# The index of the separate V gathers, made by ScalarE behind the row's weight in place of VectorE

## The chip, the cores and the metric

The kernel runs on one core of a Trainium2 chip. The metric is device time in microseconds (us) for one launch, the median of three runs. TensorE is called PE in the profile, VectorE DVE, ScalarE ACT, GpSimd POOL and SyncE SP.

## The reference, cut to what matters

Two transformer blocks run one after the other on 256 tokens of width 1024. The change lies in the last part of the second block, a feed-forward layer in which every token picks 16 of 16,384 experts for each of 8 heads:

```python
best, pos = lax.top_k(cand, K)                       # K = 16, 8 heads
idx = jnp.take_along_axis(cand_idx, pos, axis=-1)
g = jax.nn.softmax(best, axis=-1)
u = expert_u[idx]                                    # rows of 1024 floats
v = expert_v[idx]
act = jax.nn.gelu(jnp.einsum('td,thkd->thk', xt, u))
return jnp.einsum('thk,thkd->td', (g * act), v)
```

An expert whose `gelu` comes out as 0 adds nothing to its token, whatever its `v`.

## The kernel before, in words

The layer is worked as 256 "rows". A row is one choice k of 16 in one group n of 16 (8 heads by 2 blocks of 128 tokens); it covers 128 tokens, one per partition. The rows are called i = 16n + k, and their data pass through eight slots, s = i % 8.

Slots 1, 4 and 7 (`JOINT`) and the last eight rows are "joint": one indirect DMA fetches U and V of each token's expert side by side from `expert_uv`, 8 KB a token. The other 155 rows are "separate": one indirect DMA fetches U (4 KB a token), and a later one fetches V, with an index of its own, `idx_v`. That index is the expert's number where the token's weight is not 0, and the number plus 2^20 (`NO_ROW`) where it is 0. The gather leaves out every index above its bound, so a token of weight 0 moves no V.

A row's steps:

- POOL issues the gather of U, or of both (`row`, L665, L668, L672). For a separate slot it first waits for the dot of row i-8, for a joint one for PE's use of row i-8.
- DVE multiplies U with the token's activations and sums (`row_dot`, L2596).
- ACT makes `gelu` of the dot (L1762) and the weight `wts` (L1767).
- DVE makes `idx_v` of the separate rows (`pick_row`): L2605 compares the weight with 0 and multiplies by `NO_ROW`, L2610 adds the expert's number.
- POOL issues the V gather (`row_v`, L682), six rows late: behind `row(i)` in its queue comes `row_v(i - 6)`. It waits for `idx_v` and for PE's use of the slot's former row.
- ACT spreads the weight on a diagonal (`spread_weight`, L1754), at row i for a joint row and at row i + 7 for a separate one. PE multiplies the diagonal with V and adds up in PSUM (L1288, in the loop of the last groups L1331).

Each engine takes its instructions in the order in which they are written. DVE's order in the loop is `row_dot(i)`, then `pick_row(i-1)`, then one part of the top-16 search of a later group (`top_part`, L2477 to L2548), at times the softmax's end (L2585, L2589). ACT's order is `gelu`, weight and diagonals of row i, then copies of PSUM for later queries and scores, and once in each group an `Exp` (L1747) between two table loads. The expert numbers of group n stand in `idx[:, n % 3]`, written by DVE at L2548.

Of the kernel before, what the change touches and what calls it, by code (L numbers as in the profile page):

```python
# [23 lines left out]
P = 128  # L24
# [18 lines left out]
EXPK = 16  # L43
# [5 lines left out]
SLOTS = 8  # L49
# [5 lines left out]
NO_ROW = float(1 << 20)  # L55
# [9 lines left out]
ALU = mybir.AluOpType  # L65
ACT = mybir.ActivationFunctionType
# [132 lines left out]
def two_blocks(nc, wstream, x_t, mem_t, cols, const, head_gains, c_rows, positions, w_krope, w_uq, w_ukv,  # L199
               w_rg, w_ig, sub_keys, w_ada, expert_u, expert_v, out):  # L200
    with ExitStack() as ctx:
        def sb(name, shape, dt=F32):
            return ctx.enter_context(nc.sbuf_tensor(name, shape, dt))
# [6 lines left out]
        def sem(name):  # L210
            return ctx.enter_context(nc.semaphore(name))
# [119 lines left out]
        small = tk[:, 1024:1536]  # L331
# [2 lines left out]
        pk_i = sb("pk_i", [P, 112], U32)  # L334
        idx = sb("idx", [P, 3, EXPK], U32)
        idx_v = sb("idx_v", [P, SLOTS], U32)
        no_row = sb("no_row", [P, SLOTS])
        dot = sb("dot", [P, 2, EXPK])
        gel = sb("gel", [P, 8])
        wts = sb("wts", [P, 8])  # L340
# [12 lines left out]
        def colv(name, c=0):  # L353
# [59 lines left out]
        idx_ready, best_ready, gexp_ready, prob_ready, dot_ready, gelu_ready, w_ready = (  # L413
            sem("idx_ready"), sem("best_ready"), sem("gexp_ready"), sem("prob_ready"), sem("dot_ready"), sem("gelu_ready"),
            sem("w_ready"))
# [2 lines left out]
        rows_joined, joined_beside = [sem(f"rows_joined{k}") for k in range(UNDER_WAY)], sem("joined_beside")  # L418
        row_landed = [sem(f"row_landed{k}") for k in range(SLOTS)]
        v_landed = [row_landed[k] if k in JOINT else sem(f"v_landed{k}") for k in range(SLOTS)]  # L420
        tokens_marked, rows_picked = sem("tokens_marked"), sem("rows_picked")
        h2_ready = sem("h2_ready")
        diag_ready, row_used = sem("diag_ready"), sem("row_used")
        half_summed = sem("half_summed")
# [71 lines left out]
        def separate(rows):  # L496

            return rows // SLOTS * (SLOTS - len(JOINT)) + sum(k not in JOINT for k in range(rows % SLOTS))

        def joint(i):  # L500
            return i % SLOTS in JOINT or i >= LAST_FROM
# [13 lines left out]
        def spread_at(i):  # L515

            return [r for r in (i, i + 1 - SLOTS) if r >= 0 and joint(r) == (r == i)]
# [849 lines left out]
        def _(act):  # L1367
# [242 lines left out]
            for c in range(KC):  # L1610
                act.wait_ge(x_updated, due(x_updated))
                act.activation(XGH[:, c, 0:T], X[:, c, :], ACT.Copy, scale=gsf[:, c:c + 1]).then_inc(xh_ready, 1)
                if c % 2 == 0:
# [4 lines left out]
                           bias=EPS, scale=1.0 / D).then_inc(root, 1)  # L1618
# [19 lines left out]
            for c in range(KC):  # L1638
# [3 lines left out]
                               bias=colv("conv_b", c))  # L1642
# [107 lines left out]
            def spread_weight(i):  # L1750
                if SLOTS <= i < LAST_FROM:
# [2 lines left out]
                act.activation(diagonal(i), ident, ACT.Copy,  # L1754
                               scale=wts[:, i % 8:i % 8 + 1]).then_inc(diag_ready, 1)

            def weight(i):
                n, k = i // EXPK, i % EXPK
                s = i % 8
                act.wait_ge(dot_ready, i + 1)  # L1760
                b = n // (GROUPS // NB)
                act.activation(gel[:, s:s + 1], dot[:, n % 2, k:k + 1], ACT.Gelu_apprx_tanh,  # L1762
                               scale=token_rms[:, 0, b:b + 1]).then_inc(gelu_ready, 1)
                if k == 0:
                    act.wait_ge(prob_ready, n + 1)
                act.wait_ge(gelu_ready, i + 1)
                act.activation(wts[:, s:s + 1], gel[:, s:s + 1], ACT.Copy, scale=prob[:, n % 2, k:k + 1]).then_inc(w_ready, 1)  # L1767
                for r in spread_at(i):
                    spread_weight(r)

# [42 lines left out]
        def _(ve):  # L1813
# [704 lines left out]
            def decode(n, q, ks, wide=16):  # L2518
                pos = pk_i[:, 32:48][:, ks]
                row_col = lambda t: t.rearrange("p (q k) -> p q k", q=2)[:, :, ks]  # L2520
                pairs = lambda t, p: t[:, p * T:(p + 1) * T].rearrange("p (k i) -> p k i", k=16)[:, ks, 0:wide]
                m = ks.stop - ks.start
                ve.wait_ge(topk_step, own(topk_step))
                if q == 0:
                    ve.tensor_scalar(pk_i[:, 48:64][:, ks], pos, wide.bit_length() - 1, None,
                                     ALU.logical_shift_right).then_inc(topk_step, one(topk_step))
                    ve.tensor_scalar(pk_i[:, 64:80][:, ks], pos, wide - 1, None, ALU.bitwise_and).then_inc(topk_step, one(topk_step))
                elif q == 1:
                    ve.tensor_copy(row_col(small[:, 64:96]), row_col(pk_i[:, 48:80])).then_inc(topk_step, one(topk_step))
                elif q == 2:  # L2530
                    for p in range(2):
                        ve.tensor_tensor(pairs(EQ, p), small[:, 64 + 16 * p:80 + 16 * p][:, ks].unsqueeze(2).to_broadcast([P, m, wide]),
                                         iota16[:, 0:wide].unsqueeze(1).to_broadcast([P, m, wide]),
                                         ALU.is_equal).then_inc(topk_step, one(topk_step))
                elif q == 3:
                    for p in range(2):
                        ve.tensor_tensor(pairs(PROD, p), pairs(EQ, p),
                                         small[:, 32 + 16 * p:32 + 16 * p + wide].unsqueeze(1).to_broadcast([P, m, wide]),
                                         ALU.mult).then_inc(topk_step, one(topk_step))
                elif q == 4:  # L2540
                    ve.tensor_reduce(row_col(small[:, 96:128]),
                                     PROD.rearrange("p (q k i) -> p q k i", q=2, k=16)[:, :, ks, 0:wide], AXX,
                                     ALU.add).then_inc(topk_step, one(topk_step))
                    ve.wait_ge(topk_step, own(topk_step))
                    ve.scalar_tensor_tensor(small[:, 128:144][:, ks], small[:, 96:112][:, ks], float(NKEYS),
                                            small[:, 112:128][:, ks], ALU.mult, ALU.add).then_inc(topk_step, one(topk_step))
                else:
                    ve.tensor_copy(idx[:, n % 3, ks], small[:, 128:144][:, ks]).then_inc(idx_ready, 1)  # L2548

            def first_eight():  # L2550
# [45 lines left out]
                ve.tensor_tensor_reduce(row, row, H2N[n // 8], 1.0, 0.0, ALU.mult, ALU.add,  # L2596
                                        dot[:, n % 2, k:k + 1]).then_inc(dot_ready, 1)

            def pick_row(i):

                n, k, s = i // EXPK, i % EXPK, i % SLOTS
                if joint(i):
                    return
                ve.wait_ge(w_ready, i + 1)
                ve.tensor_scalar(no_row[:, s:s + 1], wts[:, s:s + 1], 0.0, NO_ROW, ALU.is_equal,  # L2605
                                 ALU.mult).then_inc(tokens_marked, 1)
                if i >= SLOTS:
                    ve.wait_ge(v_landed[s], 16 * (i // SLOTS))
                ve.wait_ge(tokens_marked, separate(i + 1))
                ve.tensor_tensor(idx_v[:, s:s + 1], no_row[:, s:s + 1], idx[:, n % 3, k:k + 1],  # L2610
                                 ALU.add).then_inc(rows_picked, 1)

            def gated_sum(b, half=slice(0, 2)):
                cols = slice(half.start * 512, half.stop * 512)
                tmp = soft[:, 0:4 * T][:, cols]
# [10 lines left out]
            for n in range(GROUPS):  # L2626
                if n == 0:
                    probabilities(0)
                if n % 8 == 0:
                    ve.wait_ge(h2_ready, 2 * (n // 8 + 1))  # L2630
                for k in range(EXPK):
                    row_dot(n * EXPK + k)
                    if n or k:
                        pick_row(n * EXPK + k - 1)
                    if n == 0 and k == 0:
                        for q in range(6):
                            decode(0, q, slice(8, EXPK))
                    if n == 0 and 3 <= k < 9:
                        if k == 3:
                            ve.wait_ge(took["act"], QUERIES_FROM + 3)  # L2640
                        for q in range(3 * (k - 3), min(3 * (k - 2), EXPK)):
                            top_part(1, q)
                    if k >= TOPS_FROM and n + 2 < GROUPS:
                        if n < 6 and k == TOPS_FROM:
                            ve.wait_ge(took["act"], SCORES_FROM + 3 * (n + 3))
                        top_part(n + 2, k - TOPS_FROM)
                    elif 0 < n < GROUPS - 1 and k < TOPS_FROM:
                        top_part(n + 1, k + EXPK - TOPS_FROM)
                    if n == 1 and k < KC:
                        ve.tensor_scalar(DGATE[:, k * P:(k + 1) * P], ident, mod[:, 40 + k:41 + k], None,  # L2650
                                         ALU.mult).then_inc(g2diag, one(g2diag))
                    if k == (6 if n else 14) and n + 1 < GROUPS:
                        probabilities(n + 1)
                    if n == 9 and k == 8:
                        ve.wait_ge(took["act"], FINAL_TAKEN)
                        ve.wait_ge(row_used, weighed_by[last_weighed[0]])
                        gated_sum(0)
# [122 lines left out]
```

## Time and profile before

| | |
|---|---|
| median of three runs | 1459.49 us (1459.19 to 1463.06) |
| profiled execution | 1462.89 us, its span 1461.3 us |
| busy, whole span | PE 94%, DVE 79%, ACT 54%, POOL 34% |
| the layer of the change | from about 865 us to the end |

The profile shows one execution. Busy time is what an engine's instructions took. An idle stretch is put down to the instruction or transfer that ended it ("<-"). The DMA share is the mean busy share of the core's 16 DMA engines, and can read a little above 1.

### The profile page before, as it was taken

Reading aid. Unit: us, or ns where it says so; the run is one execution under the profiler, and the core shown is the slowest. Engines: PE = TensorE matmul, PEld = TensorE weight load, DVE = VectorE, ACT = ScalarE, POOL = GpSimd, SP = SyncE. Lnnn points to the kernel's source line nnn. Section 1 sums busy time; section 2 is a strip of 40 time slices with the busy share of each in tenths; the row PEclk is TensorE's granted clock in tenths of the full one; section 3 lists DMA queues with packets and bytes.
Section 4 is the critical chain, followed back from the end, with each engine's and each line's share of the span. In section 5 each row is a group of like instructions: output and inputs, shape, how many; then the busy total and the mean of one; then the engine's idle time right before and its main releaser. Section 6 shows DMA issues by size and latency. Waiting matters only on the chain.

```text
span 1461.3 us, 25909 instructions
## 1 busy us (share of the span) xinstructions
PE 1375.1 (94%) x8512; PEld 1067.1 (73%) x8512; DVE 1149.6 (79%) x2772; ACT 786.8 (54%) x1768; POOL 498.5 (34%) x600
## 2 busy tenths in 40 slices
PE   9999999999999999999999999988999998888878
PEld 9898999999989999999898995444454433333333
DVE  7777788878877787678799779788878778778764
ACT  6656544456566444457786534455555554555443
POOL 1111011110110111010111025767767666767672
PEclk9999999999999999999999999999999999999999
DMA  9999999999999999999999959999999999999997
GB/s 370 339 339 343 363 403 390 396 384 350 329 352 336 387 403 390 386 391 344 324 357 334 354 179 365 394 407 400 407 400 410 400 408 409 391 394 411 404 409 307
DMA packets 141598, 542.73 MB, mean 371 GB/s; under 512 B 22654, under 2 KB 22798, under 8 KB 128064
## 3 DMA queue, kind: packets, MB, share of 16 engines
q0 software_dynamic: 101904, 396.41, 72.4%
q1 hardware_dynamic: 38880, 141.92, 25.7%
q10 hardware_dynamic: 720, 3.24, 0.6%
q8 instruction: 47, 0.77, 0.2%
q14 instruction: 47, 0.39, 0.1%
HBM read 576.08 MB, written 135.27 MB: 487 GB/s over the span
## 4 chain that ended last, share of the span: by engine, by line
PE 45%; DMA 26%; DVE 14%; issue 5%; ACT 5%; POOL 4%; POOLq 0%; DVEq 0%; ACTq 0%; SPq 0%
DMA attn<-expert_uv,idx 8%; PE PS L740 8%; PE PS L757 8%; PE PS L748 8%; DMA late<-expert_uv,idx 7%; DMA ada<-w_ada 7%; PE PS L1288 4%; PE PS L788 3%; PE PS L891 3%; DVE attn L2596 3%; DMA attn<-expert_u,idx 2%; DVE late L2596 2%; DMA ring<-wstream 2%; POOL attn L682 2%; PE PS L1000 2%
## 5 line engine op out<-in xcount | busy, mean ns | idle before, releaser
L1398 ACT ACTIVATE early_splits<-ring 128x1024 fp32r<-128x1024 f32 x166 | 175.0, 1056 | 120.2 <-PE PS L748 77.3
L1856 DVE TENSOR_TENSOR early_splits<-ring,early_splits 128x1024 fp32r<-128x1024 f32 x166 | 202.3, 1220 | 31.5 <-ACT early_splits L1398 31.3
L1762 ACT ACTIVATE gel<-dot,token_rms 128x1 f32<-128x1 f32 x256 | 75.2, 294 | 255.1 <-DVE dot L2596 253.5
L2596 DVE CUSTOM_DVE_ANT_0 late<-late,PS 128x1024 f32<-128x1024 f32 x125 | 151.7, 1214 | 61.7 <-DMA late<-expert_uv,idx 61.4
L2596 DVE CUSTOM_DVE_ANT_0 attn<-attn,PS 128x1024 f32<-128x1024 f32 x125 | 151.8, 1215 | 31.6 <-DMA attn<-expert_uv,idx 25.4
L1288 PE MATMUL PS<-late,wrg 128*128 128x512 f32 x284 | 133.4, 598 | 19.4 <-ACT wrg L1754 18.9
L1288 PE MATMUL PS<-attn,wrg 128*128 128x512 f32 x288 | 133.6, 595 | 6.5 <-ACT wrg L1754 5.7
L1331 PE MATMUL PS<-late,wrg 128*128 128x512 f32 x208 | 104.6, 629 | 32.1 <-ACT wrg L1754 32.1
L672 POOL DMA_INDIRECT attn<-expert_u,idx x93 | 87.7, 943 | 99.2 <-DVE idx L2548 70.5
L682 POOL DMA_INDIRECT attn<-expert_v,idx_v x93 | 93.1, 1001 | 72.7 <-DVE idx_v L2610 27.1
L1288 PEld LDWEIGHTS PS<-late,wrg 128*128 128x128 f32 x284 | 51.2, 190 | 87.7 <-issue 87.3
L608 POOL DMA_DIRECT2D expert_uv<-expert_v x49 | 27.0, 550 | 232.5 <-DMA expert_uv<-expert_u 219.8
L1331 PEld LDWEIGHTS PS<-late,wrg 128*128 128x128 f32 x208 | 38.5, 194 | 91.7 <-ACT wrg L1754 52.7
L1331 PE MATMUL PS<-attn,wrg 128*128 128x512 f32 x208 | 97.2, 601 | 8.3 <-ACT wrg L1754 8.3
L1288 PEld LDWEIGHTS PS<-attn,wrg 128*128 128x128 f32 x288 | 52.4, 190 | 67.6 <-issue 67.6
L1000 PE MATMUL PS<-product_split,early_splits 128*128 128x256 f32 x344 | 97.4, 283 | 3.3 <-DVE early_splits L1856 3.3
L1398 ACT ACTIVATE late_split<-ring 128x1024 fp32r<-128x1024 f32 x65 | 68.5, 1054 | 54.7 <-PE PS L748 35.6
L1004 PE MATMUL PS<-product_split,early_splits 128*128 128x256 f32 x344 | 97.2, 283 | 0.0
L1005 PE MATMUL PS<-product_split,early_splits 128*128 128x256 f32 x344 | 96.9, 282 | 0.0
L608 POOL DMA_DIRECT2D expert_uv<-expert_u x49 | 27.0, 551 | 204.8 <-DMA expert_uv<-expert_v 203.9
L1754 ACT ACTIVATE wrg<-con,wts 128x128 f32<-128x128 f32 x248 | 88.7, 392 | 9.1 <-ACT wts L1767 0.8
L1856 DVE TENSOR_TENSOR late_split<-ring,late_split 128x1024 fp32r<-128x1024 f32 x65 | 79.2, 1219 | 9.8 <-ACT late_split L1398 9.4
(467 smaller groups left out, 3365.7 us busy)
## 6 DMA issues: line engine op xcount, KB each, us to landing
ring<-wstream SPq DMA_DIRECT2D x256, 512.0 KB, 9.6
expert_uv<-expert_u POOLq DMA_DIRECT2D x64, 1024.0 KB, 14.3
expert_uv<-expert_v POOLq DMA_DIRECT2D x64, 1024.0 KB, 16.1
ada<-w_ada POOLq DMA_DIRECT2D x32, 512.0 KB, 11.9
late<-w_ada POOLq DMA_DIRECT2D x16, 512.0 KB, 14.8
late<-wstream SPq DMA_DIRECT2D x4, 512.0 KB, 10.2
attn<-expert_u,idx POOLq DMA_INDIRECT x93, 8.5
attn<-expert_v,idx_v POOLq DMA_INDIRECT x93, 7.6
```

Source lines behind the costliest of these rows:

```text
L682: gp.indirect_dma_start(UV[s][:, D:2 * D], None, expert_v, bass.IndirectOffsetOnAxis(ap=idx_v[:, s:s + 1], axis=0), bounds_check=NKEYS * N ...
L740: mm = pe.matmul(out, hi_of(u)[:, k * P:(k + 1) * P], xl[:, k, :], start=False, stop=last and k == KC - 1)
L748: mm = pe.matmul(out, hi_of(u)[:, k * P:(k + 1) * P], xh[:, k, :], start=(k == 0), stop=False)
L757: mm = pe.matmul(out, lo_of(u)[:, k * P:(k + 1) * P], xh[:, k, :], start=False, stop=fine_first and k == KC - 1)
L1000: mm = pe.matmul(out_o, whi, FH[:, par, :], start=first and o % 2 == 0, stop=False, skip_group_check=True)
L1004: pe.matmul(out_o, wlo, FH[:, par, :], start=False, stop=False, skip_group_check=True)
L1005: mm = pe.matmul(out_o, whi, FL[:, par, :], start=False, stop=last, skip_group_check=True)
L1288: mm = pe.matmul(PS[:, 2 * b + g, :], diagonal(r), place(r)[:, D + g * 512:D + (g + 1) * 512], start=r == first_weighed[b], stop=r == last ...
L1331: mm = pe.matmul(PS[:, 2 * (first // (8 * EXPK)) + g, :], DIAG[:, m, :], UV[m][:, D + g * 512:D + (g + 1) * 512], start=False, stop=False, ...
L1398: act.activation(hi_of(u), raw(u), ACT.Copy).then_inc(hi_ready, 1)
L1856: ve.tensor_tensor(lo_of(u), raw(u), hi_of(u).bitcast(F32), ALU.subtract).then_inc(units_begun, 1)
L2596: ve.tensor_tensor_reduce(row, row, H2N[n // 8], 1.0, 0.0, ALU.mult, ALU.add, dot[:, n % 2, k:k + 1]).then_inc(dot_ready, 1)
```

## The change

The two DVE instructions and the tile `no_row` go. ACT takes the step over, directly behind the weight of a separate row and ahead of the diagonals: `Sign` of the weight, `Square` of that (1 where the weight isn't 0), and an `Identity` with scale -2^20 and the bias `far`, which is the expert's number plus 2^20. DVE makes `far` once for each group, ahead of `idx`. The waits for the slot's former V gather, for the group's numbers and for its own two steps go to ACT as well.

```diff
-        no_row = sb("no_row", [P, SLOTS])
+        row_sign = sb("row_sign", [P, SLOTS])
+        far = sb("far", [P, 3, EXPK])
...
+            def pick_row(i):
+
+                n, k, s = i // EXPK, i % EXPK, i % SLOTS
+                mark = row_sign[:, s:s + 1]
+                act.wait_ge(w_ready, i + 1)
+                act.activation(mark, wts[:, s:s + 1], ACT.Sign).then_inc(rows_signed, 1)
+                act.wait_ge(rows_signed, separate(i + 1))
+                act.activation(mark, mark, ACT.Square).then_inc(rows_marked, 1)
+                if i >= SLOTS:
+                    act.wait_ge(v_landed[s], 16 * (i // SLOTS))
+                if k == 0 or i == SLOTS or i == 0:
+                    act.wait_ge(idx_ready, n + (1 if i == 0 else 2))
+                act.wait_ge(rows_marked, separate(i + 1))
+                act.activation(idx_v[:, s:s + 1], mark, ACT.Identity, scale=-NO_ROW,
+                               bias=far[:, n % 3, k:k + 1]).then_inc(rows_picked, 1)
...
                 act.activation(wts[:, s:s + 1], gel[:, s:s + 1], ACT.Copy, scale=prob[:, n % 2, k:k + 1]).then_inc(w_ready, 1)
+                if not joint(i):
+                    pick_row(i)
                 for r in spread_at(i):
                     spread_weight(r)
...
                 else:
+                    ve.tensor_scalar(far[:, n % 3, ks], small[:, 128:144][:, ks], NO_ROW, None, ALU.add)
                     ve.tensor_copy(idx[:, n % 3, ks], small[:, 128:144][:, ks]).then_inc(idx_ready, 1)
...
-            def pick_row(i):
-
-                n, k, s = i // EXPK, i % EXPK, i % SLOTS
-                if joint(i):
-                    return
-                ve.wait_ge(w_ready, i + 1)
-                ve.tensor_scalar(no_row[:, s:s + 1], wts[:, s:s + 1], 0.0, NO_ROW, ALU.is_equal,
-                                 ALU.mult).then_inc(tokens_marked, 1)
-                if i >= SLOTS:
-                    ve.wait_ge(v_landed[s], 16 * (i // SLOTS))
-                ve.wait_ge(tokens_marked, separate(i + 1))
-                ve.tensor_tensor(idx_v[:, s:s + 1], no_row[:, s:s + 1], idx[:, n % 3, k:k + 1],
-                                 ALU.add).then_inc(rows_picked, 1)
...
                     row_dot(n * EXPK + k)
-                    if n or k:
-                        pick_row(n * EXPK + k - 1)
```

## Rows read from the trace of the kernel before

**Rows 1.** Windows: us, busy (x) of PE, PEld, DVE, ACT, POOL; PE clock, DMA share, GB/s
```profile
865.00:890.00 25.00, 22.11 (x168) 19.66 (x168) 22.48 (x90) 9.68 (x31) 14.67 (x17) 1.00 0.94 359
890.00:920.00 30.00, 29.22 (x110) 16.15 (x109) 24.83 (x82) 18.92 (x50) 19.02 (x21) 1.00 0.94 337
920.00:1440.00 520.00, 455.51 (x1244) 207.98 (x1244) 409.81 (x1270) 261.27 (x776) 362.49 (x375) 0.99 1.02 405
1290.00:1300.00 10.00, 9.16 (x21) 3.54 (x20) 8.05 (x33) 4.16 (x15) 7.56 (x9) 1.00 0.97 355
1330.00:1340.00 10.00, 9.28 (x22) 3.90 (x22) 8.10 (x29) 4.25 (x15) 7.10 (x8) 1.00 1.02 411
```

**Rows 2.** Chain that ended last, near the layer's start: start, us, what
```profile
878.80 0.16 DVE no_row L2605
878.99 0.16 DVE idx_v L2610
...
887.53 0.16 DVE idx_v L2610
```

**Rows 3.** Waits from 865 us on: us in total, times, longest
```profile
ACT gel L1762 <- DVE dot L2596: 253.5, 207, 3.5
DVE late L2596 <- DMA late<-expert_uv,idx: 61.4, 47, 2.8
POOL attn L682 <- DVE idx_v L2610: 27.1, 16, 3.0
POOL attn L682 <- PE PS L1331: 12.8, 12, 2.9
POOL attn L682 <- PE PS L1288: 10.2, 7, 2.5
POOL late L682 <- PE PS L1288: 3.3, 3, 1.3
```

**Rows 4.** Groups of instructions from 865 us on: busy us, mean ns | idle before
```profile
L1754 ACT ACTIVATE wrg<-con,wts 128x128 f32<-128x128 f32 x248 | 88.7, 392 | 9.1 <-ACT wts L1767 0.8
L1767 ACT ACTIVATE wts<-gel,prob 128x1 f32<-128x1 f32 x256 | 75.5, 295 | 9.3
L1762 ACT ACTIVATE gel<-dot,token_rms 128x1 f32<-128x1 f32 x256 | 75.2, 294 | 255.1 <-DVE dot L2596 253.5
L2610 DVE TENSOR_TENSOR idx_v<-no_row,idx 128x1 uint32<-128x1 f32 x155 | 24.9, 161 | 15.8
L2605 DVE TENSOR_SCALAR no_row<-wts 128x1 f32<-128x1 f32 x155 | 23.0, 148 | 5.1 <-ACT wts L1767 4.8
L1747 ACT ACT_TABLE_LOAD x15 | 19.2, 1283 | 0.3
L2548 DVE CAST idx<-SQ 128x16 uint32<-128x16 f32 x15 | 2.7, 182 | 0.0
```

**Rows 5.** Line L1384, ScalarE on one column without a pointer operand
```profile
L1384 ACT ACTIVATE spare<-col x13: 202/203/204, 30.4 to 871.2; 128x1 f32<-128x1 f32 x13
```

**Rows 6.** Timeline near 1288 us: start, us, instruction [idle before]
```profile
1286.31 0.29 ACT L1767 ACTIVATE wts<-gel,prob 128x1 f32<-128x1 f32 x1
...
1288.80 0.16 DVE L2610 TENSOR_TENSOR idx_v<-no_row,idx 128x1 uint32<-128x1 f32 x1
...
1289.45 1.00 POOL L682 DMA_INDIRECT attn<-expert_v,idx_v  x1 [2.60 <-DVE idx_v L2610]
```

**Rows 7.** Timeline near 1136 us
```profile
1135.67 0.29 ACT L1767 ACTIVATE wts<-gel,prob 128x1 f32<-128x1 f32 x1
...
1136.26 0.16 DVE L2610 TENSOR_TENSOR idx_v<-no_row,idx 128x1 uint32<-128x1 f32 x1
```

**Rows 8.** Timeline of ScalarE near 702 us: a Gelu (L1409) and a Square (L1672)
```profile
702.33 1.28 ACT L1409 ACT_TABLE_LOAD   x1
703.63 0.38 ACT L1409 ACTIVATE late<-PS 128x256 f32<-128x256 f32 x1
703.91 0.84 ACT L1672 ACTIVATE soft<-mid 128x768 f32<-128x768 f32 x1
```

More of the change, by code:

```diff
@@ L420, in two_blocks @@
         v_landed = [row_landed[k] if k in JOINT else sem(f"v_landed{k}") for k in range(SLOTS)]
-        tokens_marked, rows_picked = sem("tokens_marked"), sem("rows_picked")
+        rows_signed, rows_marked, rows_picked = sem("rows_signed"), sem("rows_marked"), sem("rows_picked")
         h2_ready = sem("h2_ready")
```

## The prediction, made before the changed kernel ran

> **What bounds the kernel now.** I read the windows first, because a share over the whole span mixes stages. The changed lines run only in the expert layer, from 865 us on. In its long middle, 920 to 1440 us, the DMA engines are busy at a share of 1.02 and move 405 GB/s; an undisturbed 10 us there reads 411 GB/s [rows 1]. In the same stretch DVE is busy 409.81 of 520 us and ACT 261.27. So the layer is a closed ring of eight slots whose slowest station is the DMA engines. An engine's time counts only where it lets the DMA run dry, and what can be won is what the rate falls short of 411.
>
> That shortfall is 520 x (1 - 405/411) = 7.6 us in the middle. It isn't even: one 10 us stretch reads 355 [rows 1], which alone is 10 x (1 - 355/411) = 1.4 us. At 890 to 920 us it is 30 x (1 - 337/411) = 5.4 us, but there PE is busy 29.22 of 30 us and holds the ring, with DVE at 24.83. At 865 to 890 us DVE is busy 22.48 of 25 us [rows 1], and the chain that ended last goes through its picks [rows 2].
>
> The second view is the waits. What may starve the DMA is POOL standing in front of a V gather, since the next rows' gathers queue behind it. It waited 27.1 us, 16 times, for `idx_v` from DVE, and 12.8 + 10.2 + 3.3 = 26.3 us, 22 times, for PE to free a slot [rows 3]. The two are nearly equal, and the change moves them in opposite directions. That is the core of the argument. ACT waited 253.5 us for dots, so it has room; DVE waited 61.4 us for joint rows in one buffer alone, so on average it isn't the bound either [rows 3].
>
> **The change, part by part.** *Removed from DVE:* 155 picks, 24.9 + 23.0 us busy and 15.8 + 5.1 us idle in front of them [rows 4], at most 68.8 us, or 0.44 us each. In the middle that is DVE time inside a DMA-bound ring: DVE would then wait longer for landings. It is worth something where dots stood in a backlog: 68.8 / 256 = 0.27 us a row, so a dot behind two backed-up rows comes about 0.5 us earlier.
>
> *Added to DVE:* 17 additions for `far`. The nearest row is the cast of the same 16 columns beside it, 182 ns [rows 4]: 17 x 0.18 = 3 us over the layer, hidden under the same waits for landings, 3 us if that cover were gone. `idx` is made 0.2 us later, but a group or more ahead of use; I cost it at nothing.
>
> *Added to ACT:* 155 x three one-column instructions. The trace shows no `Sign` on ACT. Its nearest row is a one-column instruction without a pointer operand, 203 ns [rows 5]; `Square` is alike. The upper bound is the one-column form with a pointer, 294 to 295 ns [rows 4], and `Identity` has a pointer bias, so I take that for it. Busy time is thus 0.20 + 0.20 + 0.29 = 0.69 us, at most 0.89. Each instruction waits for the one before. `idx_v` on DVE had 15.8 / 155 = 0.10 us in front of it, with the same two waits [rows 4]; the weight behind `gelu`, with one, 9.3 / 256 = 0.04 [rows 4]. So the pick takes 0.69 + 0.04 + 0.04 + 0.10 = 0.87 us on ACT (0.7 to 1.1). Over the layer that is 155 x 0.87 = 135 us. ACT has it: 253.5 us of waiting for dots covers it [rows 3], and at (261.27 + some 140 x 0.87) / 520 = 74% it doesn't become the bound.
>
> *When the index is ready.* Before, a pick stood behind the next row's dot. Near 1288 us the weight ended at 1286.60 and `idx_v` at 1288.96, while POOL stood 2.60 us [rows 6]. ACT would have it at 1286.60 + 0.87 = 1287.47, 1.5 us earlier. Near 1136 us ACT itself was the late one, out of its table loads: the weight ended at 1135.96 and `idx_v` at 1136.42 [rows 7]. There ACT would be done at 1136.83, 0.4 us later. Of +1.5 and -0.4 I take the middle, 0.55 us earlier on each of the 16 waits: 8.8 of 27.1 us, a third.
>
> *What stands behind it on ACT.* The diagonals of the row come after the pick, and behind them PE, the slot and POOL. At five rows of eight they are 0.87 us later; against that stands the earlier dot, 0.5 us. So the 22 waits for PE grow by 0.37 us each, some 8 of 26.3 us, three tenths; by 0.87 each, 19 us, if the earlier dot is worth nothing.
>
> *The waits that move.* ACT now waits for the slot's former V gather. That gather was issued ahead of the U gathers of the rows in between, the last of which have had their dots by then; DVE's wait in the same place left only the 0.10 us above. I cost it at nothing; if the gather were late, the diagonals and the next `gelu` would queue behind it, at the cost of the lateness.
>
> *The sum.* Of the middle's 7.6 us I give half, 3.8, to each of the two waits, since they are equal in length. The index gives back a third, -1.3 us. PE's takes three tenths, +1.1 us. At the start the chain holds three picks on DVE, the first 878.80 to 879.15 and the last two about as long, less the end of the dot that they overlap [rows 2]: some 0.9 us, which go: -0.9. In all -1.1 us. The profiled execution took 1462.89 us, 1.6 more than its span and 3.4 more than the median of the runs; taken from it the sum gives 1461.8, and from the median, which I forecast, 1459.5 - 1.1 = 1458.4 us. What a measurement tells from no change is 0.3%, 4.4 us.
>
> **The rivals.**
>
> *DVE freed, the ring runs full.* If the picks behind dots are the reason for most dips, their whole half goes (3.8 us), the start gives 0.9, and half of the 5.4 us at 890 to 920 us comes back too, as DVE is busy 24.83 of 30 us there: -7.4 us, 1452.1. For it: the 2.60 us wait stands directly before the stretch that moved 355 GB/s [rows 1, 6]. Against it: PE's 29.22 of 30 us, and that most waits of POOL leave the middle's rate at 405. It needs the diagonals not to become later. I give it 0.25.
>
> *The diagonals come late, slower.* Once a group ACT leaves the rows for two table loads of 1.28 us each and an `Exp` [rows 4]. It then catches up. Per row it now needs 0.29 + 0.29 + 0.39 = 0.98 us [rows 4], afterwards 0.98 + 0.87 x 5/8 = 1.52; the 256 rows take from 865 to 1440 us, one every 2.2 us, so the catch-up slows from 1.2 to 0.7 us a row, and some five rows in each group have late diagonals instead of three. If the 0.87 us reaches the DMA at half of the 15 turns, that is +6.5 us, 1466; at all of them +13 us, 1472.5. It decides from the point at which POOL stands longer than the DMA queue holds work, as before 1290 us. For it: 22 waits for PE already. Against: ACT's 253.5 us of waiting. The Trainium skill's page "ScalarE: Activation LUTs", section "Rules for kernel authors", speaks for this rival: it gives additions and multiplications to VectorE, not ScalarE. The trace agrees as to the single step (0.69 us against 0.31 busy), but which engine has room isn't in that rule. I give it 0.21.
>
> *The change doesn't do what it says.* If `Sign` needed another table than `gelu`, each separate row would pay two loads of 1.28 us: 0.98 + 5/8 x (0.87 + 2.57) = 3.1 us a row against 2.2, or 256 x 0.9 = +230 us, 1690. A `Square` between two `gelu` needs no load: one load stands before both and none between [rows 8]; for `Sign` no row shows it. The Trainium skill's page "ScalarE: Activation LUTs", section "Table sets: the hidden batching unit", says that cheap functions appear in every set, which would make it no load. I give 0.02 to this.
>
> **How the numbers follow.** Near balance, as forecast: 0.52. Faster, as in the first rival: 0.25. Slower: 0.21 and 0.02. The forecast's own spread is that of its two halves, -1.3 - 0.9 with no loss at PE to +2.7 with PE's full 0.87 (19/26.3 x 3.8) less the rest: about 1457 to 1460. The range reaches into both rivals, to 1452.5 below and 1466 above. Faster by over 0.3%: 0.25; within 0.3%: 0.52; slower: 0.23.
>
> **What would show it.** The three ACT instructions at 0.20, 0.20 and 0.29 us and no added table loads; POOL's waits for `idx_v` shorter, and ended by ACT; its waits for PE longer; DVE's waits for landings longer by most of the 68 us; ACT's for dots shorter by some 130; the middle's rate still 403 to 408 GB/s. The prediction is wrong if that rate moves by more than 1%, if PE's wait for diagonals grows several times over, or if the V gathers move another number of bytes.

## The result, and the profile after

| | before | after |
|---|---|---|
| median of five runs each | 1459.69 us (1459.19 to 1466.72) | 1477.44 us (1474.90 to 1482.73) |
| ratio, 95% interval | | 1.0121 (1.0100 to 1.0142): slower, +17.7 us |
| span of the profiled execution | 1461.3 us | 1475.8 us |
| mean granted clock of TensorE | 0.995 | 0.986 |

The time lies far above the forecast of 1458.4 us and above the range's end of 1466. The line numbers moved: V gather L683, weigh L1289 and L1332, diagonal L1755, `Exp` L1748, pick L1763 to L1771, `gelu` L1779, weight L1784, `row_dot` L2616.

First the page's line on the transfers. Its packets and bytes are those of the kernel before (141598 and 542.73 MB), so the V gathers moved the same bytes:

```profile
DMA packets 141598, 542.73 MB, mean 368 GB/s; under 512 B 22654, under 2 KB 22798, under 8 KB 128064
```

The windows of after, as in [rows 1]: us, busy time and count of PE, PEld (PE's weight loads), DVE, ACT, POOL; PE clock, DMA share, GB/s.

```profile
865.00:890.00 25.00, 22.44 (x150) 18.07 (x149) 23.35 (x80) 15.62 (x55) 15.03 (x16) 1.00 0.98 374
890.00:920.00 30.00, 28.43 (x116) 16.30 (x115) 23.22 (x68) 24.94 (x78) 19.73 (x21) 1.00 0.97 366
920.00:1440.00 520.00, 446.26 (x1197) 205.85 (x1196) 369.05 (x971) 341.28 (x1163) 351.04 (x365) 0.97 0.99 390
```

The start became better: 374 instead of 359 GB/s and 366 instead of 337 are worth 25 x (374/359 - 1) + 30 x (366/337 - 1) = 3.6 us. The loss is in the middle: 390 instead of 405 GB/s is 520 x (1 - 390/405) = 19.3 us. The difference, 15.7 us, is about the 14.5 us between the spans. ACT is busy 341.28 of 520 us there, 66%.

The new instructions, groups of after from 865 us on: count, busy us, mean ns, idle before.

```profile
L1763 ACT ACTIVATE row_sign<-wts 128x1 f32<-128x1 f32 x155 | 31.4, 203 | 4.9
L1765 ACT ACTIVATE row_sign<-row_sign 128x1 f32<-128x1 f32 x155 | 31.5, 203 | 4.9
L1771 ACT ACTIVATE idx_v<-row_sign,far 128x1 uint32<-128x1 f32 x155 | 45.6, 294 | 15.0 <-ACT row_sign L1765 0.7
L1748 ACT ACT_TABLE_LOAD x15 | 19.2, 1283 | 0.3
L1779 ACT ACT_TABLE_LOAD x15 | 19.2, 1283 | 0.3
```

A pick takes (31.4 + 31.5 + 45.6 + 4.9 + 4.9 + 15.0) / 155 = 0.86 us on ACT, and there are no table loads beyond the two for each of the 15 `Exp`. So far all is as forecast. The waits of after from 865 us on, which answer to [rows 3] (us in total, times, longest):

```profile
ACT gel L1779 <- DVE dot L2616: 140.2, 130, 3.4
DVE late L2616 <- DMA late<-expert_uv,idx: 102.3, 60, 5.6
PE PS L1332 <- ACT wrg L1755: 44.6, 27, 3.3
PE PS L1289 <- ACT wrg L1755: 31.7, 25, 3.4
POOL attn L683 <- PE PS L1289: 29.5, 14, 6.2
POOL attn L683 <- PE PS L1332: 18.1, 8, 3.0
POOL attn L683 <- ACT idx_v L1771: 13.2, 6, 4.0
POOL late L683 <- ACT idx_v L1771: 11.1, 10, 1.4
POOL late L683 <- PE PS L1289: 2.4, 2, 1.3
```

POOL's waits for PE went from 26.3 to 29.5 + 18.1 + 2.4 = 50.0 us, in 24 instead of 22 times: hardly more of them, but up to 6.2 us long instead of 2.9. Its waits for `idx_v` hardly shrank, from 27.1 to 24.3 us. DVE, freed of the picks, only waits longer for landings. PE's own waits for a diagonal were, in the kernel before:

```profile
PE PS L1331 <- ACT wrg L1754: 40.3, 35, 2.3
PE PS L1288 <- ACT wrg L1754: 25.4, 24, 2.0
```

They went from 65.7 to 76.3 us, in 52 instead of 59 times, the longest from 2.3 to 3.4 us. So they didn't grow several times over; there are fewer and longer ones.

How one wait comes to 6.2 us is seen at the turn of a group near 1030 us, where ACT goes away for its table loads. The timeline of after, cut to what matters: start, us, engine, instruction [idle before <- what ended it].

```profile
1025.70 1.28 ACT L1748 ACT_TABLE_LOAD   x1
...
1027.51 1.28 ACT L1779 ACT_TABLE_LOAD   x1
...
1028.81 0.29 ACT L1779 ACTIVATE gel<-dot,token_rms 128x1 f32<-128x1 f32 x1
...
1029.46 0.20 ACT L1763 ACTIVATE row_sign<-wts 128x1 f32<-128x1 f32 x1
...
1031.18 0.69 ACT L1755 ACTIVATE wrg<-con,wts 128x128 f32<-128x128 f32 x2 [0.38 <-ACT wts L1784]
...
1031.72 3.75 PE L1289 MATMUL PS<-late,wrg 128*128 128x512 f32 x4 [3.38 <-ACT wrg L1755]
...
1035.27 2.93 PE L1240 MATMUL PS<-XN,ring 128*128 128x128 f32 x16
...
1038.24 0.28 ACT L1410 ACTIVATE latw<-PS 128x128 f32<-128x128 f32 x1 [3.34 <-PE PS L1240]
...
1040.78 1.00 POOL L683 DMA_INDIRECT attn<-expert_v,idx_v  x1 [6.17 <-PE PS L1289]
...
1049.29 1.22 DVE L2616 CUSTOM_DVE_ANT_0 late<-late,PS 128x1024 f32<-128x1024 f32 x1 [5.62 <-DMA late<-expert_uv,idx]
```

The same turn in the kernel before, timeline:

```profile
1024.76 1.28 ACT L1747 ACT_TABLE_LOAD   x1
...
1026.57 1.28 ACT L1762 ACT_TABLE_LOAD   x1
...
1027.86 0.29 ACT L1762 ACTIVATE gel<-dot,token_rms 128x1 f32<-128x1 f32 x1
...
1029.09 0.69 ACT L1754 ACTIVATE wrg<-con,wts 128x128 f32<-128x128 f32 x2
1029.63 1.96 PE L1288 MATMUL PS<-late,wrg 128*128 128x512 f32 x4 [1.40 <-ACT wrg L1754]
...
1031.42 1.95 PE L1239 MATMUL PS<-XN,ring 128*128 128x128 f32 x16
...
1033.41 0.28 ACT L1409 ACTIVATE latw<-PS 128x128 f32<-128x128 f32 x1 [0.20 <-PE PS L1239]
```

Between the second load's end and the diagonals ACT needs 1.2 us before and 2.4 after; it also left 0.94 us later. PE, which waits for that diagonal, stands 3.38 us instead of 1.40. Then the same four matmuls take 3.75 instead of 1.96 us, and the sixteen of a query 2.93 instead of 1.95. The windows of after, in stretches of 2 us, show why and what follows:

```profile
1028.00:1030.00 2.00, 0.34 (x1) 0.00 (x0) 1.80 (x5) 1.80 (x6) 1.66 (x2) 1.00 1.04 424
1030.00:1032.00 2.00, 0.28 (x1) 0.31 (x2) 2.00 (x5) 1.58 (x6) 0.93 (x1) 0.62 0.99 404
1032.00:1034.00 2.00, 2.00 (x3) 0.87 (x3) 1.70 (x7) 1.78 (x8) 1.39 (x3) 0.50 1.04 418
...
1038.00:1040.00 2.00, 2.00 (x7) 0.99 (x7) 1.66 (x6) 1.63 (x6) 0.00 (x0) 1.00 0.47 188
1040.00:1042.00 2.00, 2.00 (x6) 0.86 (x5) 1.72 (x7) 1.69 (x7) 1.00 (x1) 1.00 0.09 33
```

PE was busy 0.62 of 4 us, the granted clock fell to 0.50, the 1.2 GHz level, before the matmuls began, and the slots that PE frees came later still. POOL stood, and some 8 us behind PE's idle stretch the DMA engines ran dry, at 33 GB/s. Added up in windows of 1 us from 865 us on, the clock is at its lower level for 37.9 us in after, in ten stretches, of which eight begin 4 to 7 us behind the first table load of a turn; in before it is 12.7 us in four.

### The profile page after: what moved, and what is told of

It reads as the page before. It is cut to its first block, busy times and chain, and to the rows that moved or that the text cites. A ratio compares the mean times of both kernels' runs of the same rounds, so it can differ in the third digit from the quotient of the medians.

```text
span 1475.8 us, 26082 instructions
## 1 busy us (share of the span) xinstructions
PE 1382.5 (94%) x8512; PEld 1074.0 (73%) x8512; DVE 1119.7 (76%) x2479; ACT 884.8 (60%) x2233; POOL 498.7 (34%) x600
## 2 busy tenths in 40 slices
DMA packets 141598, 542.73 MB, mean 368 GB/s; under 512 B 22654, under 2 KB 22798, under 8 KB 128064
## 4 chain that ended last, share of the span: by engine, by line
PE 57%; DMA 16%; ACT 7%; DVE 7%; issue 6%; POOL 6%; POOLq 0%; ACTq 0%; DVEq 0%
DMA attn<-expert_u,idx 10%; PE PS L758 9%; PE PS L749 9%; PE PS L741 9%; PE PS L1289 3%; PE PS L789 3%; PE PS L1332 3%; PE PS L892 3%; PE PS L1001 2%; PE PS L1005 2%; PE PS L1006 2%; DMA attn<-expert_uv,idx 2%; PE PS L1240 2%; DMA ada<-w_ada 2%; DMA late<-expert_uv,idx 2%
## 5 line engine op out<-in xcount | busy, mean ns | idle before, releaser
L2616 DVE CUSTOM_DVE_ANT_0 late<-late,PS 128x1024 f32<-128x1024 f32 x125 | 152.0, 1216 | 103.0 <-DMA late<-expert_uv,idx 102.3
L2616 DVE CUSTOM_DVE_ANT_0 attn<-attn,PS 128x1024 f32<-128x1024 f32 x125 | 152.1, 1217 | 60.7 <-DMA attn<-expert_uv,idx 41.5
L1289 PE MATMUL PS<-late,wrg 128*128 128x512 f32 x284 | 136.8, 611 | 25.6 <-ACT wrg L1755 25.6
L1779 ACT ACTIVATE gel<-dot,token_rms 128x1 f32<-128x1 f32 x256 | 73.9, 289 | 140.6 <-DVE dot L2616 140.2
L1332 PE MATMUL PS<-late,wrg 128*128 128x512 f32 x208 | 106.2, 640 | 37.2 <-ACT wrg L1755 37.1
L1289 PE MATMUL PS<-attn,wrg 128*128 128x512 f32 x288 | 133.5, 595 | 6.7 <-ACT wrg L1755 6.1
L683 POOL DMA_INDIRECT attn<-expert_v,idx_v x93 | 93.1, 1001 | 83.9 <-PE PS L1289 29.5
L1289 PEld LDWEIGHTS PS<-late,wrg 128*128 128x128 f32 x284 | 52.0, 192 | 94.4 <-issue 94.3
L1332 PEld LDWEIGHTS PS<-late,wrg 128*128 128x128 f32 x208 | 39.3, 197 | 96.6 <-ACT wrg L1755 56.4
L1332 PE MATMUL PS<-attn,wrg 128*128 128x512 f32 x208 | 98.6, 611 | 7.5 <-ACT wrg L1755 7.5
L1289 PEld LDWEIGHTS PS<-attn,wrg 128*128 128x128 f32 x288 | 52.6, 191 | 67.5 <-issue 67.5
L609 POOL DMA_DIRECT2D expert_uv<-expert_u x49 | 27.1, 553 | 205.4 <-DMA expert_uv<-expert_v 204.4
L1755 ACT ACTIVATE wrg<-con,wts 128x128 f32<-128x128 f32 x248 | 88.8, 392 | 8.9 <-ACT wts L1784 0.4
L1875 DVE TENSOR_TENSOR late_split<-ring,late_split 128x1024 fp32r<-128x1024 f32 x65 | 79.3, 1219 | 11.2 <-ACT late_split L1399 11.0
```

Of the source, the lines that this page charges most:

```text
L683: gp.indirect_dma_start(UV[s][:, D:2 * D], None, expert_v, bass.IndirectOffsetOnAxis(ap=idx_v[:, s:s + 1], axis=0), bounds_check=NKEYS * N ...
L1289: mm = pe.matmul(PS[:, 2 * b + g, :], diagonal(r), place(r)[:, D + g * 512:D + (g + 1) * 512], start=r == first_weighed[b], stop=r == last ...
L1332: mm = pe.matmul(PS[:, 2 * (first // (8 * EXPK)) + g, :], DIAG[:, m, :], UV[m][:, D + g * 512:D + (g + 1) * 512], start=False, stop=False, ...
L1875: ve.tensor_tensor(lo_of(u), raw(u), hi_of(u).bitcast(F32), ALU.subtract).then_inc(units_begun, 1)
```

## The experiments

Each kernel is compared with the kernel before on the same chip; the rates are those of its profiled execution. A turn is the place in a group where `exp_best` stands, behind its third row: a table load, the `Exp` and a second table load. "Filled" means three added matmuls whose result nobody uses. The two halves of the middle, before and after:

```profile
920.00:1210.00 290.00, 263.91 (x831) 130.66 (x831) 233.66 (x739) 152.07 (x450) 203.03 (x211) 1.00 1.02 405
1210.00:1430.00 220.00, 182.58 (x395) 73.74 (x394) 171.61 (x523) 105.12 (x313) 153.72 (x160) 0.98 1.02 403
```

```profile
920.00:1210.00 290.00, 260.17 (x800) 129.56 (x799) 206.96 (x557) 192.17 (x656) 193.75 (x202) 0.98 0.99 387
1210.00:1430.00 220.00, 178.96 (x384) 73.42 (x382) 157.08 (x406) 143.79 (x488) 150.34 (x155) 0.96 1.00 393
```

| run | ratio to before, 95% interval | GB/s at 920 to 1210 / 1210 to 1430 us |
|---|---|---|
| before / after | 1 / 1.0121 | 405 / 403; 387 / 393 |
| e1 pick behind the diagonals | 1.0104 (1.0065 to 1.0142) | 392 / 389 |
| e2 three more on ACT, ahead | 1.0146 (1.0101 to 1.0191) | 385 / 394 |
| e3 three more on ACT, behind | 1.0096 (1.0050 to 1.0141) | 396 / 398 |
| e4 after, PE filled, groups 9 to 14 | 1.0065 (1.0027 to 1.0104) | 388 / 403 |
| e10 the same, away from the turn | 1.0125 (1.0089 to 1.0161) | 388 / 392 |
| e8 before, filled as e4 | 1.0010 (0.9994 to 1.0025) | 404 / 402 |
| e5 before without loads | 1.0028 (1.0013 to 1.0043) | 405 / 404 |
| e6 after without loads | 0.9978 (0.9956 to 1.0001) | 404 / 406 |
| e9 e6 with five plain copies | 1.0092 (1.0059 to 1.0125) | 398 / 399 |
| e7 picks around the turn on DVE | 0.9999 (0.9980 to 1.0019) | 406 / 403 |
| e13 after, filled, groups 1 to 7 | 1.0143 (1.0128 to 1.0158) | 383 / 393 |
| e14 after, both filled | 1.0105 (1.0075 to 1.0135) | 382 / 407 |
| e15 e13 away from the turn | 1.0131 (1.0116 to 1.0146) | 385 / 394 |
| e12 before with `Tanh` | 0.9908 (0.9878 to 0.9939) | 355 / 366 |
| e11 after with `Tanh` | 0.9832 (0.9802 to 0.9863) | 357 / 356 |

**Is it the order, or the work?** e1 moves the pick behind the diagonals:

```diff
-                if not joint(i):
-                    pick_row(i)
                 for r in spread_at(i):
                     spread_weight(r)
+                if not joint(i):
+                    pick_row(i)
```

> The changed kernel, with one thing moved: ScalarE spreads the diagonals of a row first and makes the V index of the row behind them. Theory A (the three instructions stand ahead of the diagonals, so TensorE starves after the table loads, its clock falls to the lower level, slots come free late and the DMA runs dry): most of the 18 us comes back, 1459 to 1466 us, and the mean granted clock rises from 0.986 to 0.992 or more. Rival B (ScalarE makes the index too late after the table loads, so POOL stands in front of the V gather): the index is now later still by 0.4 to 0.7 us, 1478 to 1485 us. Rival C (ScalarE has simply too much to do in all, so every gelu behind a pick is late, in whatever order): no change, 1474 to 1480 us.

e2 and e3 take the kernel before, with its picks on DVE, and give ACT three more instructions of the same forms whose result nobody reads, ahead of the diagonals or behind them:

```diff
+                if not joint(i):
+                    three_more(i)
                 for r in spread_at(i):
                     spread_weight(r)
```

> The kernel before, VectorE's picks and all, with three instructions of the same forms put on ScalarE between the weight and the diagonals of each separate row; their result goes to a tile that nobody reads. Theory A (late diagonals): as slow as the changed kernel, 1473 to 1482 us, though the index still comes from VectorE. Rival B (late index from ScalarE): no slower than before, 1458 to 1463 us. Rival C (too much work on ScalarE): 1473 to 1482 us, as theory A; the next kernel tells the two apart.

> The kernel before with the same three instructions on ScalarE, but behind the diagonals. The sum of ScalarE's work is that of the run with them ahead. Theory A (late diagonals): 1459 to 1466 us. Rival B: 1458 to 1463 us. Rival C (too much work on ScalarE in all): 1473 to 1482 us.

The order alone does nothing that can be measured: 1476.83 us. The added work alone makes the loss: 1483.61 us ahead and 1474.96 behind, with DVE's picks left as they were. So neither the way the index is made nor DVE sets the loss, but ACT's time. Behind the diagonals it costs somewhat less, though the two intervals overlap.

**Is it PE's idle stretch and the clock?** e4 puts three matmuls, whose result is overwritten, before the fifth row of groups 9 to 14, where PE waits for ACT; e10 puts them before the thirteenth, e8 does as e4 in the kernel before.

```diff
+FILL_AT, FILLS = 4, 3
...
+                        if k == FILL_AT:
+                            for _ in range(FILLS):
+                                pe.matmul(PS[:, 4, :], ident, con[:, 0:512], start=True, stop=True)
```

> The changed kernel; in six of the last seven groups TensorE does three matmuls of 512 columns, whose result nobody reads, in a PSUM bank that is free by then, ahead of row 4 of the group, which is where it stands idle for the diagonal that ScalarE's table loads delay. This adds about 16 us of TensorE work. If the fall of the clock behind the idle stretch is a part of the cause (theory A with the clock): the clock stays at its upper level in those groups, mean 0.990 or more, and the time falls in spite of the added work, 1468 to 1474 us. If lateness alone counts: the added work only costs, 1477 to 1485 us. Rivals B and C: the same, 1477 us or more.

> The control to the changed kernel with three idle matmuls ahead of row 4 of six late groups: the same matmuls ahead of row 12, half a group away from the table loads. Theory A with the clock (the matmuls help because they fill the idle stretch): here they don't, 1.2 to 1.8% above the kernel before, and the stretches at the lower clock stay. If any added TensorE work keeps the clock up: 0.5 to 0.8% above, as with row 4.

> The kernel before with the three matmuls whose result nobody reads ahead of row 4, in six of the last seven groups, as in the changed kernel with them. If the clock's fall costs the kernel before something too (three stretches of 3.4 us at the lower level before 1440 us): those stretches go and the time is the same or up to 4 us shorter, 1455 to 1460 us. If the work added costs more than the clock gives back: 1460 to 1466 us.

Windows of e4, whose groups 9 to 14 are nearly the second line:

```profile
920.00:1210.00 290.00, 259.22 (x814) 129.00 (x813) 207.72 (x561) 193.36 (x662) 194.42 (x202) 0.99 1.00 388
1210.00:1430.00 220.00, 192.61 (x427) 78.93 (x426) 161.13 (x415) 147.65 (x499) 153.55 (x160) 0.99 1.02 403
```

and the second line for e10:

```profile
1210.00:1430.00 220.00, 191.49 (x416) 79.78 (x414) 156.09 (x403) 143.29 (x485) 149.44 (x155) 0.96 1.00 392
```

The same PE work in the idle place brings the clock from 0.96 to 0.99 and the rate from after's 393 back to the 403 GB/s of before; away from that place it brings nothing. POOL's waits for PE's matmuls of this half (L1332 in after) go from 18.1 us to 12.9 in e4, where the kernel before had 12.8 [rows 3]. The kernel before gains nothing by the fill; PE stood shorter at its turns (1.40 us above). So in this half, where PE has room, the loss goes through PE's idle stretch and the low clock that comes with it: 17.1 us of low clock in after and e10, 3.4 in e4. The low clock by itself isn't the loss: the kernel before has 10.2 us of it here and moves 403 GB/s.

**Is it the turn?** e5 and e6 take the table loads away: a scaled copy stands for the `Exp` of groups 1 to 15, whose softmax is thus left out. The bytes stay the same. e9 puts ACT time back into e6 without a load: five plain copies, three ahead of the place and two behind it, 530 ns each.

```diff
-                act.activation(gexp[:, par, 0:EXPK], best2[:, par, :], ACT.Exp, bias=gexp[:, par, 17:18],
...
+                act.activation(gexp[:, par, 0:EXPK], best2[:, par, :], ACT.Copy,
                                scale=token_rms[:, 0, b:b + 1], accum_out=gexp[:, par, 16:17]).then_inc(gexp_ready, 1)
```

> The kernel before with the Exp of 15 groups replaced by a scaled copy of the same form, so that ScalarE's two table loads in each of those groups go; the softmax of these groups is left out. It is the base for the next run. The hole of about 3.1 us in ScalarE goes, and with it most idle time of TensorE and the stretches at the lower clock in the last groups (10 us in all before). Expected by each theory: somewhat faster than before, 1450 to 1458 us.

> The changed kernel with the same replacement (the softmax of 15 groups is left out, and the table loads with it). Theory D (the harm is done at the group turns: the hole of the table loads and the picks behind it add up, the backlog of rows drains slower, TensorE stands idle and its clock falls): without the hole the change costs little, within 4 us of the kernel before without the loads, and the clock is 0.994 or more. Rival C (three more instructions a row delay every row, with or without a hole): 10 us or more above it.

> The changed kernel without Exp and table loads (the softmax of 15 groups is left out, as before), with five plain copies of 128x400 on ScalarE around the place, 2.7 us in all, which nobody reads. Theory D (the length of the hole counts, not that it is a table load): the slowness comes back, 0.8 to 1.5% above the kernel before. If it was something about the table loads themselves: as without them, within 0.3% of the kernel before.

e7 leaves the change as it is except around the turn: the separate ones of rows 1 to 7 in each group from the second on (rows 2, 3, 5 and 6; row 2 stands directly ahead of the turn), 60 of 155 picks, are made on DVE again.

```diff
+        def near_turn(i):
+            return i >= EXPK and 1 <= i % EXPK < 8 and not joint(i)
...
-                if not joint(i):
+                if not joint(i) and not near_turn(i):
                     pick_row(i)
```

> The changed kernel, with the picks of the separate rows 1 to 7 of each group but the first (60 of 155, those that follow the table loads) made by VectorE as before, and the other 95 by ScalarE. Theory D (harm at the group turns): close to the kernel before, 1457 to 1464 us, with a clock of 0.992 or more. Rival C (each pick on ScalarE costs the same wherever it stands): 95/155 of the 18 us stays, 1469 to 1472 us.

Without ACT's absence the change is no loss, and even a gain beside e5, which has none either: 0.9978 / 1.0028 = 0.995, about 7 us by the ratios and 4.6 by the medians. The loads as such cost the kernel before nothing (e5 was to be faster and wasn't). Five plain copies, 5 x 0.53 = 2.65 us a turn, take that gain away and cost as much as the whole change nearly did: from 0.9978 to 1.0092. So it is the absence that counts, not that it is a table load; its length was not varied. And with 95 picks left on ACT away from the turns, e7 is as fast as before. Windows of e7:

```profile
920.00:1210.00 290.00, 265.55 (x832) 130.89 (x833) 224.33 (x650) 183.72 (x596) 203.77 (x211) 1.00 1.02 406
1210.00:1430.00 220.00, 179.64 (x390) 72.04 (x389) 163.44 (x453) 128.25 (x420) 152.31 (x159) 0.98 1.01 403
```

One rival is not tested apart: that ACT's work costs nothing up to some sum and then does, wherever it stands. From 920 to 1430 us ACT is busy 311.97 and 314.11 of 510 us in e7 and e6, without a loss, and 335.96, 338.11 and 341.45 in after, e9 and e2, with one; no run leaves the picks around the turns on ACT and moves others away. Against it stands e4, where ACT is busy 147.65 of 220 us from 1210 us on, more than the 143.79 of after, at 403 GB/s.

**Is the first half the same?** e4 left 388 GB/s at 920 to 1210 us. There the PSUM banks are in use, so the idle matmuls have zero weights and add into the running sum, before the fifth row of groups 1 to 7 (e13), in both halves (e14), or before the thirteenth row (e15).

```diff
+                if i % EXPK == 4 and EXPK <= i < 8 * EXPK:
+                    for _ in range(FILLS):
+                        pe.matmul(PS[:, 0, :], blank[:], con[:, 0:512], start=False, stop=False, skip_group_check=True)
```

> The changed kernel with three idle matmuls (zero weights, added into the running sum) before the fifth row of groups 1 to 7. The clock theory: the loss of the layer's first half is the same as in its second, PE idle at the turn and then at half clock; the rate from 920 to 1210 us rises from 387 to 398 GB/s or more, and the time falls by 6 to 9 us, to 1468 to 1471 us (ratio 1.006 to 1.008). The backlog theory: in this half ScalarE's own lateness sets the loss, the rate stays at 386 to 390 GB/s and the time at 1475 to 1479 us (1.011 to 1.013).

> The changed kernel filled in groups 1 to 7 and 9 to 14. The clock theory: both halves come back, 1460 to 1465 us (ratio 1.000 to 1.004), both rates at 400 GB/s or more. The backlog theory: as with the second half filled alone, 1469 to 1473 us (1.006 to 1.009), with 386 to 390 GB/s from 920 to 1210 us.

> The control: the same idle matmuls in groups 1 to 7 before the thirteenth row, away from the turn. Both theories: no gain, 1475 to 1481 us (ratio 1.011 to 1.014). If it gains as much as at the turn, what helps is not the idle place.

Windows of e13, the half and a dip in it:

```profile
920.00:1210.00 290.00, 272.01 (x846) 135.23 (x845) 206.65 (x559) 192.63 (x659) 191.99 (x200) 0.99 0.99 383
...
1082.00:1084.00 2.00, 2.00 (x9) 1.06 (x8) 1.54 (x5) 1.01 (x4) 1.46 (x2) 1.00 0.38 98
```

Here the fills gain nothing, at the turn as little as elsewhere, and e14, with both halves filled, is no faster than e4 with the second alone (1.0105 and 1.0065). In e13 PE is busy 272.01 of 290 us, and in the dip shown the DMA runs dry at full clock, with PE never idle. The kernel before had PE at 263.91 of 290 us here, 91%, against 182.58 of 220, 83%, in the second half: this half also makes queries and scores. So there is little room for a fill, whose three matmuls took 2.74 us each time, and little to make up lateness of ACT in.

In the profiled execution of after most of this half's loss lies in the three stretches of 36 us that hold its 13.7 us of low clock: from 992, 1028 and 1172 us they lose 4.4, 5.8 and 2.5 us against 410 GB/s, where those of before lose 0.8, 0.4 and 0.3. That is 11.2 of the 12.7 us by which the two kernels differ in this half. But a loss here doesn't need the low clock. The profiled execution of e3 has none of it in this half:

```profile
920.00:1210.00 290.00, 261.27 (x825) 129.41 (x823) 228.19 (x724) 197.64 (x676) 199.27 (x207) 1.00 1.01 396
```

It still falls 290 x (1 - 396/405) = 6.4 us behind before. And e4 and e10, which leave this half of after as it is, had 6.8 us of low clock instead of 13.7 and the same 388 GB/s. e13 loses as much as after with the clock at its lower level only from 1138 us on. So in this half ACT's lateness costs at full clock too; how the loss splits between that and the clock stays open.

**Without table loads, with a softmax.** e11 and e12 make the exponential of groups 1 to 15 as (1 + t) / (1 - t) with t = `Tanh` of half the argument, which needs no load between two `gelu`, and four small DVE instructions a group. Weights below some 1e-7 of the largest become exactly 0 (an estimate from the spacing of 32-bit floats near 1).

```diff
-                act.activation(gexp[:, par, 0:EXPK], best2[:, par, :], ACT.Exp, bias=gexp[:, par, 17:18],
-                               scale=token_rms[:, 0, b:b + 1], accum_out=gexp[:, par, 16:17]).then_inc(gexp_ready, 1)
...
+                act.activation(gexp[:, par, 0:EXPK], best2[:, par, :], ACT.Tanh, bias=gexp[:, par, 17:18],
+                               scale=token_half[:, b:b + 1]).then_inc(gexp_ready, 1)
```

> The changed kernel with the exponential of 15 groups worked out as (1 + t)/(1 - t), t the Tanh of half the argument, which needs no table load beside the gelu; the sum, one reciprocal and the product go to VectorE, four more small instructions a group. Theory D: no hole, so the change shows its gain: 0.1 to 0.6% under the kernel before. Rival C: 1% or more above it.

> The kernel before with the same Tanh in place of the Exp, to see what the table loads cost it: by the run without Exp and loads (ratio 1.0028) they cost it nothing, so within 0.3% of the kernel before. If they do cost it something: 0.3% or more under it.

The page's line on the transfers of e12:

```profile
DMA packets 141597, 512.93 MB, mean 356 GB/s; under 512 B 29934, under 2 KB 30078, under 8 KB 128064
```

and the first half's window of e11:

```profile
920.00:1210.00 290.00, 271.60 (x834) 132.96 (x833) 228.48 (x647) 187.39 (x686) 208.47 (x216) 0.99 0.97 357
```

e12 gained where no gain was expected. A weight of exactly 0 needs no row of V, and 29.8 MB less are gathered than before; as e5, without loads and with the bytes of before, gained nothing, that is the likely reason. The layer's balance is another one here: the rate is down to 357 GB/s while the DMA share still reads 0.97, and PE is busy 271.60 of 290 us. Which of the two holds the ring isn't shown. With the same bytes on both sides the change is worth 0.9832 / 0.9908 = 0.992, some 11 us, and e11 is with 1435.38 us the fastest kernel of the study.

## Why the prediction was wrong

- **What bounds the kernel:** right, and the reason for the result: the rate of the middle fell by 3.7% and the time followed. That the DMA runs dry where POOL stands was right too.
- **The price of the pick and of `Sign`:** right, 0.86 us for 0.87, and no further load. The wait for the slot's former V gather, which moved to ACT, was rightly put at nothing beyond 0.10 us: 15.0 / 155. The Trainium skill's page "ScalarE: Activation LUTs", section "Table sets: the hidden batching unit", has cheap functions in every set, without naming `Sign`; the trace agrees, with 155 `Sign` and only the 30 loads around the `Exp`. The rival of 1690 us fell.
- **The index earlier:** hardly. POOL's waits for it fell by 2.8 us, not by 8.8. The longest, 4.0 us, ends at 1186.70 us, behind the turn of 1173.83 us, where ACT itself is late.
- **What stands behind it on ACT:** this step failed. It gave each of 22 waits for PE 0.37 us, at most 0.87, and priced them by their share of the 7.6 us: +1.1 us. Measured were 23.7 us more, beyond the bound of 19, and the middle lost 19.3 us. By the prediction's own price the 23.7 us would be 23.7/26.3 x 3.8 = 3.4 us. The lateness isn't spread over the waits: at the turn shown it adds up over the rows that are caught up behind it, becomes idle time of PE, and that is followed by slow matmuls. At the end of the wait of 6.2 us that came of it the DMA ran at 33 GB/s, which a price by the sum of waits doesn't have.
- **Cover:** ACT's 253.5 us of waiting [rows 3] were taken as room, at 74% with the gaps between the steps; busy time alone is 66%. The room was there, but not behind the turn, where ACT stands in the way of PE with 1.2 us before and 2.4 after.
- **The start:** right in sign; 3.6 us came back instead of 0.9, as the rival with DVE freed had it (0.9 and half of 5.4).
- **The slower rival** had the place, the slower catch-up and the condition, "from the point at which POOL stands longer than the DMA queue holds work", but charged each turn only with the pick's 0.87 us. That it is the catch-up and not the diagonals' place behind the pick agrees with e1. Its 1466 to 1472.5 us were too small, and its chance of 0.21 too. No step of the prediction had TensorE's clock in it, though the row for the middle showed 0.99 [rows 1].
- **The rule on ScalarE** ("ScalarE: Activation LUTs", section "Rules for kernel authors", of the Trainium skill) ends on the side of the result, ratio 1.0121. What decides here isn't in it: by e6 and e11 the same step on ScalarE is a gain as soon as ScalarE doesn't go away once a group.

Shown are: ACT's added work as the cause (e2, e3), that it costs only with ACT's absence once a group (e6, e9) and, but for the rival of ACT's sum, only around it (e7), and in the second half PE's idle stretch with its low clock as the way (e4, e10). In the first half the low clock isn't needed for a loss (e3), and the way stays open.

## What to carry to other kernels

An engine's mean share says nothing on whether work can be moved to it: look for the place where it goes away, how long, and how much faster than its consumers it is while it catches up; here 66% busy was too much behind an absence of some 3 us. Idle time of an engine downstream can be lost twice, if slower work follows it, as on PE here, or if that engine has no room to catch up. Shorten the absence first (a function that needs no table load): without it the move paid here (e6 beside e5, e11 beside e12). Or keep the work near it on the other engine: then the rest of the move cost nothing here, and gained nothing (e7).

## What the runs showed of the hardware

- TensorE's granted clock fell to its 1.2 GHz level within an idle stretch in which PE was busy 0.62 of 4 us, and the matmuls behind it that take 1.96 us took 3.75. With three matmuls in the idle place of six groups there were 3.4 us at that level from 1210 to 1430 us (e4), with the same matmuls elsewhere 17.1 (e10), as in after.
- `Sign`, `Square` and `Identity` (after) and `Tanh` (e11) ran between two `gelu` without a table load; on one column an instruction took 203 ns without and 294 ns with a pointer operand.
